# Order of work in the first iterations of the FFNs, with four smaller moves, in a two-block transformer kernel

## The diff under test

- The fourth unit of the program is added to BY_DVE, and `low(3)` is put between the sums of squares.
- FFN 0 and 1: the norm's matmul is issued within u2's first tile, after its second step, instead of ahead of u1's second tile.
- FFN 0 and 1: variance and root come first in the first iteration's work on VectorE and ScalarE. In FFN 0 the scaled rows, the sums for block 6 and block 6 itself move behind them: the scaled rows behind the root, `sum6` behind the gates, `block6` behind block 5.
- In a part's first iteration that has a held-back unit of the down projection, the weight copies run one pass behind, so the `kept` copy comes ahead of them.
- The root for the latent of the keys and values is taken, and used, one part of FFN 2 later.
- The head constants are loaded behind four more weight loads.
- In FFNs 2, 3 and 4, parts 1 and 2, last iteration, the first matmul of pass 2 (start=True) is issued twice.

```diff
--- before.py
+++ after.py
@@ -184,7 +184,7 @@
 for _u, _unit in enumerate(UNITS):
     U0.setdefault(_unit.stage, _u)
 
-BY_DVE = {0, 1, 2}
+BY_DVE = {0, 1, 2, 3}
 for _f in range(5):
     for _part, _pairs in enumerate(PAIRS):
         _first = U0[f"dn{_f}{_part}"]
@@ -579,8 +579,6 @@
             for j in range(4):
                 load(kpart(w["w_o"][0], 0, 4, 2 * j * P, 2 * (j + 1) * P))
             load_ffn(3)
-            sp.wait_ge(dve_done, at("dve", f"up:gu3{len(PAIRS) - 1}:{PAIRS[-1] - 1}"))
-            sp.dma_start(heads[0:HROWS, :], w["heads"]).then_inc(s_h, 16)
             win = w["w_in_2"][0]
 
             def load_pair(c):
@@ -589,6 +587,9 @@
 
             for e in range(4):
                 load_pair(SEC["qk"[e // 2]] + 2 * (e % 2) * P)
+                if e == 1:
+                    sp.wait_ge(dve_done, at("dve", f"up:gu3{len(PAIRS) - 1}:{PAIRS[-1] - 1}"))
+                    sp.dma_start(heads[0:HROWS, :], w["heads"]).then_inc(s_h, 16)
             for j in range(4):
                 load(kpart(win, 2 * j, 2, SEC["v"], SEC["v"] + CW))
             for p in range(2):
@@ -722,10 +723,7 @@
                 for p, only in runs:
                     i, what, e = PLAIN.index(p), p[0], int(p[1]) - 1
                     b = XI[(1, 2)[e]]
-                    if only == 1:
-                        if p == "u1":
-                            ffn_stats(f, 0)
-                    else:
+                    if only != 1:
                         weights(U0[st] + i)
                     for j, k in ([(j, k) for k in range(KP) for j in range(2)] if p == "g1" else
                                  [(j, k) for j in range(2) for k in range(KP) if only in (None, j)]):
@@ -744,6 +742,8 @@
                                                        skip_group_check=True)
                         if k == KP - 1 and (e or j):
                             done(ins, f"{st}:0:{p}.{j}")
+                        if p == "u2" and only == 0 and k == 1:
+                            ffn_stats(f, 0)
                     if p == "g1" and f > 2:
                         ffn_stats(f, 0)
 
@@ -791,10 +791,12 @@
                                     wh, wl = (t[:, (u + i) % RING, c:c + P] for t in (wH, wL))
                                     xh, xl = (t[:, XI[p], k, :] for t in (bH, bL))
                                     for q, (lhs, rhs) in enumerate(((wh, xh), (wh, xl), (wl, xh))):
-                                        ins = nc.tensor.matmul(ps[:, 2 * s + j, 0:TH], lhs, rhs,
-                                                               start=p in (1, 5, 2) and k == q == 0,
-                                                               stop=p in (2, 3, 4) and k == KP - 1 and q == 2,
-                                                               skip_group_check=True)
+                                        begin = p in (1, 5, 2) and k == q == 0
+                                        again = f > 1 and 0 < part < 3 and begin and p == 2 and it == n - 1 and j == 0
+                                        for _ in range(1 + again):
+                                            ins = nc.tensor.matmul(ps[:, 2 * s + j, 0:TH], lhs, rhs, start=begin,
+                                                                   stop=p in (2, 3, 4) and k == KP - 1 and q == 2,
+                                                                   skip_group_check=True)
                                 done(ins, f"{st}:{it}:{p}.{j}")
                             if f == 2 and part == 0 and it == 1 and p == 3:
                                 borrow("kv", T1, 3 - x, f"ss:kv:{KKV - 1}")
@@ -1337,16 +1339,26 @@
                         on_dve(f"{st}:0:g{j}")
                         fn(nc.scalar.activation(t2[:, j, 0:T], t1[:, j, 0:T], ACT.Silu), f"{st}:0:silu{j}")
 
-                for k in range(KP):
-                    block6(f, k)
+                if f:
+                    for k in range(KP):
+                        block6(f, k)
                 if f < 2:
+                    root(f"f{f}", T)
+                    if not f:
+                        for k in range(KP):
+                            scaled_block(f, k, gain)
                     high(u + RING, f"{st}:0:g1.1")
-                    high(u + 1 + RING, f"{st}:0:g2.1")
-                    root(f"f{f}", T)
+                    if f:
+                        high(u + 1 + RING, f"{st}:0:g2.1")
                     silu()
+                    if not f:
+                        high(u + 1 + RING, f"{st}:0:g2.1")
                     on_pe(f"{st}:0:u1.1")
                     for k in range(KP):
                         block5(f, k, gain)
+                    if not f:
+                        for k in range(KP):
+                            block6(f, k)
                     high(u + 2 + RING, f"{st}:0:u1.1")
                     high(u + 3 + RING, f"{st}:0:u2.1")
                 else:
@@ -1421,10 +1433,11 @@
                         silu(0)
                     if p == 4 and it == PAIRS[part] - 1:
                         hidden_high(f, f"{st}:{it}")
-                    if not (part == 0 and p == 2) and not (p == 1 and kept_back):
-                        for j in range(ready, i + 1):
+                    if not (part == 0 and p == 2):
+                        upto = i if kept_back and p != order[-1] else i + 1
+                        for j in range(ready, upto):
                             high(u + j + RING, f"{st}:{it}:{order[j]}.1")
-                        ready = i + 1
+                        ready = upto
                     if p == 1 and before:
                         hidden_high(f, before)
                     if part == 0 and p == 5:
@@ -1450,9 +1463,6 @@
                         else:
                             before = gating(f, part, it, before, None if it else kept_back)
                     st = f"dn{f}{part}"
-                    if f == 2 and part == 0:
-                        on_dve("var:kv")
-                        fn(nc.scalar.activation(sd[:, :], var[:, :], ACT.Abs_reciprocal_sqrt), "sd:kv")
                     for dg in range(2):
                         steps = down_steps(n, dg, part)
                         for js in steps[:-1]:
@@ -1465,6 +1475,9 @@
                             continue
                         for j in steps[-1]:
                             after(st, dg * n + j, f"{st}:{4 * dg + 3}")
+                    if f == 2 and part == 1:
+                        on_dve("var:kv")
+                        fn(nc.scalar.activation(sd[:, :], var[:, :], ACT.Abs_reciprocal_sqrt), "sd:kv")
 
             act.wait_ge(s_g, 16)
             fn(nc.scalar.activation(gcol("q_norm_g_2", 0), gcol("q_norm_g_2", 0), ACT.Copy, scale=1 / np.sqrt(DV)),
@@ -1482,8 +1495,6 @@
             for k in range(2, KD):
                 square(0, k)
             high(4)
-            for k in range(KP):
-                scaled_block(0, k, ("ffn1_norm",))
             ffn(0, ("ffn1_norm",), "pool", ("mix_norm",))
             on_dve("rd:st:pool")
             fn(nc.scalar.activation(psd, pvar, ACT.Abs_reciprocal_sqrt), "sd:pool")
@@ -1943,20 +1954,28 @@
                            f"rd:{name}:u{j}", *([f"{name}:m"] if j else []))
 
                 own()
-                for k in range(KP):
-                    sum6(f, k, gain)
-                for k in range(KP):
-                    block6(f, k)
+                if f:
+                    for k in range(KP):
+                        sum6(f, k, gain)
+                    for k in range(KP):
+                        block6(f, k)
                 if f < 2:
+                    variance(f"f{f}", T, D)
                     sums(u + RING, f"{name}:g1.1")
-                    scales(f"f{f}", T)
+                    rsqrt(rs[:, 0:T], var[:, 0:T], sd[:, 0:T], f"sd:f{f}")
                     own()
                     gates()
                     sums(u + 2 + RING, f"{name}:u1.1")
                     low(u + RING)
+                    if not f:
+                        for k in range(KP):
+                            sum6(f, k, gain)
                     for k in range(KP):
                         block5(f, k, gain)
                     ups()
+                    if not f:
+                        for k in range(KP):
+                            block6(f, k)
                     sums(u + 3 + RING, f"{name}:u2.1")
                     low(u + 2 + RING)
                 else:
@@ -2051,7 +2070,7 @@
                         do(V.tensor_tensor(m[:, :, TH:T], m[:, :, TH:T], t2[:, :, TH:T], ALU.mult), f"up:{name}")
                     if part or p not in (1, 5):
                         lows(u + i + RING)
-                    if f == 2 and (part, it, p) == (1, 0, 1):
+                    if f == 2 and (part, it, p) == (2, 0, 1):
                         latent_rsqrt("kv", T1)
                         own()
                         for k in range(KKV):
@@ -2114,6 +2133,8 @@
                 difference(0, k)
```

(2 more changed lines are left out.)

## What the kernel has to compute

```
def rmsnorm(x, g):
    xf = x.astype(jnp.float32)
    xf = xf * lax.rsqrt(jnp.mean(xf * xf, axis=-1, keepdims=True) + EPS)
    return xf.astype(x.dtype) * g

def swiglu(h, w_gate, w_up, w_down):
    return (jax.nn.silu(h @ w_gate) * (h @ w_up)) @ w_down

h = h + 0.5 * swiglu(rmsnorm(h, g), w_gate, w_up, w_down)
```

## Baseline

| | us |
|---|---|
| median of 3 runs | 2430.12 (2422.89 to 2431.43) |
| profiled execution, its own time | 2429.52 |
| its span | 2427.3 |
| TensorE busy (PE) | 2404.4 |
| TensorE weight loads (PEld) | 2199.2 |
| VectorE busy | 1550.6 |
| ScalarE busy | 1448.5 |
| GpSimd busy | 286.0 |

### Profiler output for the unedited kernel

How to read it: one execution, slowest core, us unless ns; L and a number is a source line. 1 busy time by engine, 2 the same in 40 slices (tenths; PEclk the granted TensorE clock), 3 DMA queues, 4 the chain that set the end, 5 groups by cost and what they waited for, 6 DMA issues and landing times. The chain is left out here.

```text
span 2427.3 us, 39984 instructions
## 1 busy us (share of the span) xinstructions
PE 2404.4 (99%) x16206; PEld 2199.2 (91%) x16206; DVE 1550.6 (64%) x2172; ACT 1448.5 (60%) x1885; POOL 286.0 (12%) x336
## 2 busy tenths in 40 slices
PE   7999999999999999999999999999999999999999
PEld 7999999999999999998689999977777788999998
DVE  7756656867565867665777576653776433676674
ACT  7547366554476674477775564766765465654743
POOL 0101010110011010011001110111001111010100
PEclk9999999999999999999999999999999999999999
DMA  7757594685588595588347776986556888576866
GB/s 206 174 152 190 148 227 97 156 218 122 147 204 206 132 216 150 147 208 208 70 88 192 181 169 156 231 183 148 117 122 148 187 181 190 134 182 167 200 160 153
DMA packets 245062, 404.49 MB, mean 167 GB/s; under 512 B 12384, under 2 KB 170720, under 8 KB 244880
## 3 DMA queue, kind: packets, MB, share of 16 engines
q0 software_dynamic: 47808, 174.08, 39.1%
q1 hardware_dynamic: 197072, 227.85, 29.1%
HBM read 225.73 MB, written 2.10 MB: 94 GB/s over the span
## 5 line engine op out<-in xcount | busy, mean ns | idle before, releaser
L794 PE MATMUL ps<-xbH,wH 128*128 128x256 f32 (+1 forms) x2800 | 786.2, 281 | 2.4 <-DVE m L2022 1.2
L794 PE MATMUL ps<-xbL,wH 128*128 128x256 f32 (+1 forms) x2800 | 785.4, 281 | 0.0
L794 PE MATMUL ps<-xbH,wL 128*128 128x256 f32 (+1 forms) x2800 | 784.7, 280 | 0.0
L627 POOL DMA_DIRECT2D wL<-raw x332 | 285.8, 861 | 2114.0 <-ACT wL L1238 2087.1
L794 PEld LDWEIGHTS ps<-xbH,wH 128*128 128x128 f32 x2800 | 525.9, 188 | 4.0 <-issue 2.2
L794 PEld LDWEIGHTS ps<-xbL,wH 128*128 128x128 f32 x2800 | 526.3, 188 | 0.4
L794 PEld LDWEIGHTS ps<-xbH,wL 128*128 128x128 f32 x2800 | 525.1, 188 | 0.0
L1238 ACT ACTIVATE wL<-raw 128x1024 fp32r<-128x1024 f32 x332 | 350.0, 1055 | 190.2 <-PE ps L669 156.7
L1252 ACT ACTIVATE wH<-wS 128x1024 fp32r<-128x1024 f32 x200 | 212.4, 1062 | 408.0 <-DVE wS L1775 395.7
L1256 ACT ACTIVATE wH<-raw 128x1024 fp32r<-128x1024 f32 x375 | 392.6, 1047 | 77.6 <-PE ps L669 64.4
L669 PE MATMUL ps<-aH,wH 128*128 128x256 f32 (+1 forms) x1232 | 350.9, 331 | 1.4 <-issue 1.3
(11 more groups left out here) (303 smaller groups left out, 3165.9 us busy)
## 6 DMA issues: line engine op xcount, KB each, us to landing
wL<-raw POOLq DMA_DIRECT2D x332, 512.0 KB, 5.7
raw<-in_ffn_w_gate SPq DMA_DIRECT2D x88, 512.0 KB, 5.3
raw<-in_ffn_w_up SPq DMA_DIRECT2D x88, 512.0 KB, 6.1
raw<-in_ffn_w_down SPq DMA_DIRECT2D x88, 512.0 KB, 5.7
raw<-in_w_in SPq DMA_DIRECT2D x56, 512.0 KB, 4.2
raw<-in_w_ffn_in SPq DMA_DIRECT2D x44, 512.0 KB, 5.7
raw<-in_w_ffn_out SPq DMA_DIRECT2D x22, 512.0 KB, 4.7
raw<-in_w_o SPq DMA_DIRECT2D x12, 512.0 KB, 5.3
```

Source lines behind the costliest of these rows:

```text
L627: nc.gpsimd.dma_start(wL[:, u % RING, :], raw[:, UNITS[u].raw % RAW, :], accum_op=ALU.add).then_inc(lo_in[u % RING], 16)
L794: ins = nc.tensor.matmul(ps[:, 2 * s + j, 0:TH], lhs, rhs, start=p in (1, 5, 2) and k == q == 0, stop=p in (2, 3, 4) and k == KP - 1 and q ...
```

## Timing with the edit

The edit hardly moved the run time (-0.30%).

The kernel after takes 2424.72 us (median of 20 runs, 2416.26 to 2432.26), the kernel before, on the same chip, 2431.35 us (20 runs, 2422.89 to 2436.07). The ratio is 0.9970, with a 95% interval of 0.9961 to 0.9980: 6.6 us less, and by the interval 4.9 to 9.5 us less. The profiled execution of after took 2424.62 us, its span is 2422.5 us.

A forecast was written before the change was run, and what follows sets the result against it. TensorE was taken to set the time, with other engines' work hidden behind it. Gaps of 4.5 us less 0.7 us of added matmuls gave 3.8 us off 2430.1; keeping 3.6 gave 2426.5 us, range 2421 to 2432.

The forecast's parts named there:

- the half per cent: Whole kernel: time within 0.5% of before, given 0.96; faster or slower by over 0.5% given 0.02 each.
- What bounds it: Whole kernel: TensorE, busy 2404.4 of 2427.3 us, sets the time; only its idle time or added matmuls move the end.
- Removed gaps: First two iterations of the 528-token FFNs: TensorE waits that the diff can remove, 4.5 us at best.
- 1.0 us for the DMA: Fourth weight unit: low part comes from VectorE, so the wait for the accumulating DMA goes, 1.0 us.
- 1.6 for the variance: FFN 0 and 1: sums of squares issued inside u2's first half, so two waits of 0.8 us go.
- 0.7 for the gates: Root ahead of other ScalarE work, sixth block's preparation behind the gates: the 0.7 us wait for these should go.
- 1.2 for the sums in m: Same moves of root and sixth block's preparation: most of the 1.2 us wait on these sums should go.
- a way to a slower kernel through block 6: FFN 0's second iteration: pass 6 needs the later-made block; with deferred weight copies, 2 to 4 us each, near 2435 us.
- Kept copies, latent root, head constants: Moved ScalarE copies, root and constants: off the path, freeing buffers where TensorE hardly waits; given nothing.
- The doubled matmul: Three FFNs, two parts each: six extra matmuls on the path at 0.113 us, 0.7 us slower in all.

## Review

### Why the prediction was right in its range and wrong in a term

The measured time, 2424.7 us, lies in the range of 2421 to 2432 us, and 0.27% faster is within the half per cent. The gain was forecast as 3.6 us and measured as 6.6 us (4.9 to 9.5). The range held no change at all as well (before took 2431.4 us), so that the time fell into it says little for the mechanism: one term of the sum was too large and the other had the wrong sign, and the two errors work against each other. That part of the hit is luck.

**What bounds it: right, but not what follows from it.** TensorE is busy for all but some 20 us, before and after, at the full granted clock, and the whole change is 0.3%. The prediction concluded that only idle time of TensorE, or matmuls added to it, can move the end. That step failed: the pace of the same matmuls at the same clock moves it too. In FFNs 2 to 4 matmuls of 256 columns start every 113.3 ns (fast) or every 117.8 ns (slow), and 504 of them, a part of an FFN's gate and up products, take 57.12 or 59.36 us.

**Removed gaps: the right ones, and 4.5 us was too much.** The prediction took off 1.0 us for the DMA, 1.6 for the variance, 0.7 for the gates and 1.2 for the sums in m, the product of gate and up. The first three are gone from the waits of after. The last is not: 0.9 us of it stand in FFN 0 as before, and the other 0.3 us lay in FFN 3, which the reordering doesn't touch. And FFN 0's second iteration has two new waits, 0.4 and 0.5 us, ahead of passes 6 and 7. The prediction named a way to a slower kernel through block 6, that pass 6 would wait for it. The size was smaller and the path another: block 6 was ready 2.9 us ahead of pass 6, but its 1.5 us on VectorE stood ahead of a sum of weights, and behind that sum came ScalarE's weight copy and then its `kept` copy of an intermediate result, which pass 6 waits for and which ended 0.10 us ahead of TensorE's start. That this order is the cause is read from one trace's times; no run moved block 6 alone. FFN 0's first iteration fell from 29.36 to 26.61 us, its second rose from 22.38 to 23.38 us, its first down projection rose by 0.22 us, FFN 1's first iteration fell from 25.38 to 24.32 us: 2.6 us in all, in place of 4.5. From the first matmul to FFN 2's part 1, the three traces with the reordering take 828.1 to 829.6 us and the five without it 831.7 to 832.9, 3.3 us less by their means. With this reordering alone the kernel took 2427.3 us where before took 2431.9.

**Kept copies, latent root, head constants: nothing, and that held.** The kernel with these and the doubled matmul took 2425.9 us, with the doubled matmul alone 2426.3 us.

**The doubled matmul: wrong in its sign.** The prediction charged six times 0.113 us, 0.7 us of added work on the path. But added to the kernel before by itself, it made it faster, 2426.3 us for 2431.9 us, ratio 0.9981 (0.9966 to 0.9996). The step failed because it took one pace for all matmuls from one row, the 57.12 us of a part in FFN 4. The same 504 matmuls took 59.36 us in the parts of FFNs 2 and 3 of the same trace, with TensorE as busy and at the same clock. Two windows of 40 us, one in each, would have shown the two paces before: 342 matmuls in one, 355 in the other. That an extra matmul can lead from the slow pace to the fast one, only the runs show.

**The main cause of the outcome** is thus twofold: gaps removed in the first iterations of FFNs 0 and 1 (2.6 us between the two traces, 3.3 us by the means of all eight), and the pace of the matmuls in FFNs 2 to 4, which the doubled matmul makes fast more often. In the three traces without the doubled matmul, a part that followed a slow one was slow 16 times of 16; in the three with it, 7 of 9 were fast, 2.24 us less for each part of 504. The profiled executions of before and after alone don't show the second half: before's had drawn the fast pace in FFN 4 without any doubled matmul, and pace accounts for some 0.3 us of their difference. From FFN 2's part 1 to the start of the last down projection the traces without it take 1550.0, 1555.4 and 1554.6 us, those with it 1548.3, 1546.3 and 1540.4 us, their means 8 us apart. As each is one execution and gaps redraw the pace, the times of many runs are the better measure: 5.6 us by the medians with the double alone, and the whole change without it has 0.9985 (0.9968 to 1.0001) where the whole change has 0.9970 (0.9961 to 0.9980).

**Why it works: a count of three, shown; what in the engine makes it, open.** Each product is three matmuls, wH*xH, wH*xL and wL*xH. In a slow stream one interval of each three is longer (118.33 ns), and an extra matmul moves its place among the three products by one step, two by two steps, three not at all, 17 times of 17. From one of the three places the next part was fast, 8 times of 8, from the other two slow, 25 times of 25. With three additional matmuls no slow part of four turned fast, and the gain was gone (ratio 1.0005, 0.9993 to 1.0018). Between two parts stands a down projection with 512 columns, and the program changes to it behind a wL*xH in every run. So what counts is the stream's own place in its three at that change, and neither the break nor the operand ahead of it. Whether the three comes from there being three products no run tests. Why a fast stream went on fast into the next part whatever was added (13 of 13), and what differs inside TensorE, no trace here can tell.

**What stays open.** How much of the 6.6 us each half has can't be read to better than about 3 us either way: each comparison is that uncertain, because single executions of one kernel differ by up to 17 us. By the medians the reordering alone has 4.6 us and the doubled matmul alone 5.6 us, which add up to more than the whole. Nine parts at 2.24 us are 20 us, an estimate from these rows of what the pace alone can move, and of the same size as that spread. That the spread is this pace was not tested.

### What to carry to other kernels

- Before pricing a matmul from one row, count the matmuls in equal windows of several stages. A busy share of 99% and a clock of 1.00 stood here beside two paces 4% apart.
- In a long stream of like matmuls, adding one can change the pace of the next stage. Judge such an edit by the pace of the next stage, over many runs, and try the full cycle (here three) as the control.
- Reordering for one wait moves the work that stood there. Look at all that stands behind it on its engine, and not only for its first consumer: here 2.75 us won in one iteration were followed by 1.0 us lost in the next, while the block that was moved came in time.

### What the runs showed of the hardware

- A 256-column fp32r matmul with its own weight load follows the one ahead by 113.3 ns or by 117.8 ns, at the same granted clock of 1.00 (2.4 GHz): 504 of them take 57.12 or 59.36 us. The pace lasts for whole parts, through a down projection and into the next part, and changes mostly at small gaps; once, in FFN 2's part 2 of after, it fell behind 5 passes with no gap in sight. The Trainium skill, "TensorE: Matmul & The Clock Gate", section "Back-to-back issue gap", states N/2.4 + 2.5 ns for warm isolated matmuls, which makes an estimated 109.2 ns at 256 columns. This trace's faster pace is 4 ns above that and the slower 9 ns; the measurement decides.
- At 512 columns the interval settles near 229 ns whatever the pace of the part ahead; only the first two or three intervals differ, by up to 10 ns, and they tell the phase. By the same formula for isolated matmuls it would be an estimated 215.8 ns; the trace has 229.
- In a slow stream the intervals repeat in threes, 118.33 ns once and 117.33 to 117.67 ns twice, and the place of the long one is kept over whole parts and 144 matmuls of 512 columns.
- The one-look profile can mislead by more than the effect: the profiled execution of the reordering alone had a span of 2429.3 us, 2 us longer than that of before, while the median of its 12 runs, 2427.3 us, is 4.6 us below that of before.
